# Gated DeltaNet beside its input projection: another order of groups, pauses and conv channels

## The edit

The order of the weight blocks becomes b, a (channels 0 to 3), then for each half of the heads k, v, q and one mixed block with two b and two a tiles (channels 4 and 5 behind the first half, 6 and 7 behind the second), then z. A mixed block is loaded by two transfers of 256 columns for each ring slot instead of one of 512. Chunk 0 of a half starts behind the v tiles of the half, chunk 1 behind the q tiles. Chunks 1 and 2 get a pause behind `decay` and one behind `lvl0`; chunk 0 loses the one behind `apply`. The waits that count loads and silus follow.

```diff
-BLOCKS = [("b", 0), ("a", 0)] + [("c", o + 4 * hh) for hh in range(2) for o in (8, 16, 0)] + \
-    [("b", 4), ("a", 4), ("z", 0), ("z", 4)]
+BLOCKS = [("b", 0), ("a", 0)]
+for _hh in range(2):
+    BLOCKS += [("c", o + 4 * _hh) for o in (8, 16, 0)] + [("ba", 4 + 2 * _hh)]
+BLOCKS += [("z", 0), ("z", 4)]
...
+        elif kind == "ba":
+            tiles += [("ba"[j // 2], first + j % 2, b, j) for j in range(4)]
+            b += 1
...
+LAST_V = [max(n for n, tl in enumerate(TILES) if tl[0] == "c" and tl[1] // 4 == 4 + hh) for hh in range(2)]
...
+def loads_through(b):
+    return sum(2 if BLOCKS[i][0] == "ba" else 1 for i in range(b % 3, b + 1, 3))
...
-PAUSE_AFTER = {"turn": 1, "apply": 1}
+PAUSE_AFTER = [{"turn": 1}] + [{"turn": 1, "decay": 1, "lvl0": 1, "apply": 1}] * 2
...
-    q, half = 0, -1
+    q = 0
     for c, hh in GROUPS:
-        if hh != half:
-
-            q, half = max(q, 4 * (LAST_C[hh] + 1) + 2), hh
+
+        q = max(q, 4 * ((LAST_C[hh] + 1) if c else (LAST_V[hh] + 2)) + 2)
         for event in delta_events("pe", c):
             if q < len(slots):
                 slots[q] = True
-            q += 1 + PAUSE_AFTER.get(event, 0)
+            q += 1 + PAUSE_AFTER[c].get(event, 0)
...
+FIRST_STEP = LAST_V[0] + 2
...
-                    c0 = FIRST_COLUMN[BLOCKS[b][0]] + P * BLOCKS[b][1]
-                    sp.dma_start(slot[s].rearrange("p (k n) -> p k n", k=4),
-                                 w_in_v[:, 4 * g:4 * g + 4, c0:c0 + 512]).then_inc(slot_full[s], 16)
+                    kinds, first = BLOCKS[b]
+                    wide = 512 // len(kinds)
+                    for i, kind in enumerate(kinds):
+                        c0 = FIRST_COLUMN[kind] + P * first
+                        sp.dma_start(slot[s].rearrange("p (k n) -> p k n", k=4)[:, :, wide * i:wide * (i + 1)],
+                                     w_in_v[:, 4 * g:4 * g + 4, c0:c0 + wide]).then_inc(slot_full[s], 16)
...
-                    pe.wait_ge(slot_full[s], 16 * (b // 3 + 1))
+                    pe.wait_ge(slot_full[s], 16 * loads_through(b))
...
-                    pe.wait_ge(silu_done, QKV // 2 * (hh + 1))
+                    pe.wait_ge(silu_done, QKV // 2 * hh + (12 if c else 8))
...
-                        pe.wait_ge(slot_full[n_k], 16 * SLOT_USES)
+                        pe.wait_ge(slot_full[n_k], 16 * (loads_through(len(BLOCKS) - 3 + n_k // 4) + 1))
...
-                if n > LAST_C[0]:
+                if n >= FIRST_STEP:
```

## What the kernel has to compute

```python
def conformer_conv(glu_a, glu_b, ...):
    y = glu_a * jax.nn.sigmoid(glu_b)
    y = causal_depthwise_conv(y, w_dw) + b_dw      # 31 taps, 1024 channels
    ...                                            # norm by groups of 128, silu

def gated_deltanet(qkv, z, beta_logit, decay_logit, ...):
    qkv = silu(causal_depthwise_conv(qkv, sc_w))   # 4 taps
    q, k, v = ...                                  # 8 heads of 128, q and k normalised
    o = chunk_gated_delta_rule(q, k, v, beta, g)
    o = o * rsqrt(mean(o * o) + EPS) * norm_g
    return o * silu(z)

def chunk_gated_delta_rule(q, k, v, beta, g):
    gc = cumsum(g)
    decay = exp(where(incl, gc[:, None] - gc[None, :], -inf))
    a_mat = where(strict, (kb @ k.T) * decay, 0) + eye
    u, w = triangular_solve(a_mat, [vb, kb * exp(gc)])
    intra = (q @ k.T) * decay
    # from chunk to chunk, with the state s of each head
    v_new = u - w @ s
    o = (q * exp(gc)) @ s + intra @ v_new
    s = s * g_last + k_dec.T @ v_new
```

## The kernel as it stood

| | before |
|---|---|
| median of 3 runs | 1597.41 us (1595.76 to 1597.69) |
| profiled execution | 1596.7 us, span 1594.8 us |
| PE busy | 1542.3 us (97%) |
| DVE busy | 558.9 us (35%) |
| ACT busy | 248.4 us (16%) |
| POOL busy | 53.4 us (3%) |

### Profiler output for the unedited kernel

The page is one execution under the profiler, slowest core; times in us unless marked ns, Lnnn a source line. Parts: engine busy times, 40 slices in busy tenths (PEclk is TensorE's granted clock), DMA queues, the critical chain, the costliest instruction groups (busy, mean ns, idle before and its releaser), DMA issues.

```text
span 1594.8 us, 19630 instructions
## 1 busy us (share of the span) xinstructions
PE 1542.3 (97%) x8083; PEld 842.4 (53%) x8083; DVE 558.9 (35%) x1150; ACT 248.4 (16%) x494; POOL 53.4 (3%) x57
## 2 busy tenths in 40 slices
PE   8999989898989999999999999999999999999997
PEld 6878777777767444444344344344344344344432
DVE  2675334435888502313213212222222221321323
ACT  2024433421111201200000000000000100100003
POOL 0000020202120000000000000000000000000000
PEclk9999999999999999999999999999999999999999
DMA  9634333023232416799999999999999999999995
GB/s 351 203 134 145 106 106 107 27 80 106 106 106 76 189 41 276 293 373 427 428 429 429 429 427 428 428 430 428 427 429 428 429 429 429 427 428 428 429 429 205
DMA packets 65350, 479.50 MB, mean 301 GB/s; under 512 B 11377, under 2 KB 11906, under 8 KB 37762
## 3 DMA queue, kind: packets, MB, share of 16 engines
q1 hardware_dynamic: 65008, 478.55, 73.1%
q10 hardware_dynamic: 290, 0.23, 0.1%
HBM read 476.66 MB, written 2.10 MB: 300 GB/s over the span
## 4 chain that ended last, share of the span: by engine, by line
PE 71%; DMA 20%; DVE 6%; ACT 1%; issue 1%; SPq 1%; POOL 0%; ACTq 0%; DVEq 0%
DMA ring<-in_w_up_dram 19%; PE bank L691 19%; PE bank L1017 19%; PE bank L1040 9%; PE bank L1087 7%; PE bank L839 7%; PE bank L982 2%; DVE region_m L1609 1%; PE bank L1033 1%; DVE region_m L1640 1%; PE bank L760 1%; PE bank L777 1%; SPq L555 1%; DVE region_h L1564 0%; PE bank L654 0%
## 5 line engine op out<-in xcount | busy, mean ns | idle before, releaser
L1017 PE MATMUL bank<-ring,region_m 128*64 128x512 f32 x2048 | 456.2, 596 | 7.9 <-DMA ring<-in_w_up_dram 7.9
L691 PE MATMUL bank<-region_u,ring 128*128 128x272 f32 (+1 forms) x1536 | 375.1, 397 | 0.0
L691 PEld LDWEIGHTS bank<-region_u,ring 128*128 128x128 f32 x1536 | 285.5, 191 | 55.5 <-issue 0.9
L1017 PEld LDWEIGHTS bank<-ring,region_m 128*64 128x64 f32 x2048 | 141.4, 137 | 283.4 <-issue 262.9
L1040 PE MATMUL bank<-region_qy,region_s 128*64 128x512 f32 x992 | 218.2, 592 | 0.5 <-issue 0.5
L1040 PEld LDWEIGHTS bank<-region_qy,region_s 128*64 128x64 f32 x992 | 71.7, 137 | 141.1 <-issue 141.1
L1848 DVE TENSOR_TENSOR region_s<-region_s,bank 64x512 f32<-64x512 f32 x32 | 22.1, 691 | 349.6 <-ACT region_s L1353 349.6
L1864 DVE TENSOR_TENSOR region_h<-region_h,bank 128x512 f32<-128x512 f32 x128 | 88.0, 688 | 78.8 <-PE bank L1087 78.8
L982 PEld LDWEIGHTS bank<-region_m,region_u 128*128 128x128 f32 x960 | 108.4, 192 | 12.2 <-issue 12.2
L1087 PE MATMUL bank<-region_m 128*128 128x512 f32 x256 | 114.8, 600 | 0.0
L982 PE MATMUL bank<-region_m,region_u 128*128 128x128 f32 x960 | 111.2, 277 | 0.0
(11 more groups left out here) (269 smaller groups left out, 907.4 us busy)
## 6 DMA issues: line engine op xcount, KB each, us to landing
ring<-in_w_gate_dram SPq DMA_DIRECT2D x63, 2048.0 KB, 12.2
ring<-in_w_up_dram SPq DMA_DIRECT2D x63, 2048.0 KB, 16.7
region_qy<-in_w_down_dram SPq DMA_DIRECT2D x62, 2048.0 KB, 15.6
ring<-in_w_in_dram SPq DMA_DIRECT2D x48, 1024.0 KB, 7.2
ring<-in_w_out_dram SPq DMA_DIRECT2D x12, 1024.0 KB, 5.1
region_qy<-in_w_out_dram SPq DMA_DIRECT2D x4, 1024.0 KB, 11.4
ring<-in_w_down_dram SPq DMA_DIRECT2D x2, 2048.0 KB, 26.5
region_qy<-in_x_dram SPq DMA_DIRECT2D x2, 1024.0 KB, 7.1
```

The source lines that it names most:

```text
L691: last = mm(banks[n % 2][:, 0:width], slot[s][:, 512 * k + P * j:512 * k + P * (j + 1)], uT[:, 4 * g + k, T - width:T], start=g == k == 0, ...
L1017: last = mm(banks[x_][CAP * v:CAP * (v + 1), :], uTe[:, 4 * g + k, CAP * x_:CAP * (x_ + 1)], w_gu[v][:, k0:k0 + 512], start=g == k == 0, s ...
```

## Measured

About level: a run takes 0.37% less time than it did.

The kernel after took 1590.53 us (median of 7 runs, 1589.58 to 1592.38) where the kernel before took 1597.41 us in 7 runs beside it: the ratio is 0.9963, with a 95% interval from 0.9952 to 0.9975. That is 6 to 7 us faster, and 1585 us was forecast, within 1579 to 1592: the time lies inside the range, the gain is about half of the 12.4 us that were expected.

The account below looks back on a forecast made before the run. TensorE was taken to set the projection stage's time, its idle time reaching the end: 1597.4 us less 14.5 us of filled waits plus 2 us for level-update waits gave 1585 us, expected between 1579 and 1592 us.

Parts of the forecast that it names:

- Idle time there reaches the end: Projection stage: TensorE sets its time over 48 tiles of four quarters, and every idle microsecond there moves the end.
- The mask waits: First level's transposes waiting for GpSimd's mask, 7.8 us over four 128-token groups: a second quarter leaves roughly 0.1 us per group.
- The early start of the 16-token groups: 16-token groups start beside tiles that depend on nothing of theirs, freeing quarters; the last step still falls inside the last tile.
- The right-hand side: Second level's products waiting for VectorE, 8.8 us over four 128-token groups: a second quarter leaves roughly 0.4 us per group.
- The order is free, and the pauses bring the gain: Projection stage: added quarters at both waits take about 14.5 us off; no cost was counted for the early group start.
- The level updates would get worse by 2 us: Beside the z tiles, where VectorE nearly paces: TensorE's 4.6 us of waits for level updates may grow, allowed for with 2 us.

## Review

### Why the gain was half of the forecast

The forecast said that TensorE's idle time in the projection stage reaches the end of the kernel, that a free quarter behind `decay` and one behind `lvl0` of each 128-token group would fill 14.5 of 16.6 us of waits, that some 2 us would be given back elsewhere, and that the rest of the change is free. The mask is GpSimd's product that TensorE's part of `lvl0` needs, the right-hand side is VectorE's part of `lvl0`, a level update is VectorE's part of one of the levels behind it; taps are the operations of the 31-tap convolution, two of them to each quarter.

**Idle time there reaches the end: right.** TensorE's waits of this stage went from 25.6 us (7.8 for the mask, 8.8 for the right-hand side, 5.1 for level updates, 2.2 for the output's scaling, 1.7 for the last gate) to 18.2 us (2.4, 8.5, 2.4, 2.2, 2.7), 7.4 us less. Some 2 us of that were lost again to stretches at 1.2 GHz, 5.07 us are left in the output projection at 525 us, and the two profiled executions differ by 4.7 us at their end. The medians are 6.9 us apart, the ratio is 0.9963 (0.9952 to 0.9975).

**The mask waits: right but for the 16-token groups.** In the four 128-token groups 7.8 us became 0.3 us. The early start of the 16-token groups, taken to be free because the q tiles need nothing of them, costs 1.1 us in each. In the trace of the first of them ScalarE stands between: it silus a tile and loads two tables around it (1.28 us each) before it comes to its part of `decay`, which the mask needs.

**The right-hand side: the step that failed.** The forecast left 0.4 us of wait per group. Measured were 0.3 and 0.3 us in the chunk 1 groups, and 3.1 and 4.7 us in the chunk 2 groups, where the waits had been 2.2 and 2.3 us: 8.5 us in all instead of 1.6. This is the main cause of the missing half. The right-hand side alone takes VectorE 3.8 us, about as long as the two quarters that TensorE has to fill (3.6 to 3.8 us), so all of the time by which VectorE begins it late becomes a wait. In the chunk 1 groups VectorE's queue was empty. In chunk 2, with a pause behind `decay`, `lvl0` falls on the first quarter of a tile, and in VectorE's program two pairs of taps (4.33 us for four) and the own work of the tile that has just ended (a short convolution of 2 us or a z gate of 3 us) now come before the right-hand side. In the last group that is 7.3 us of work, begun only 3.3 us before TensorE's part was done; VectorE came 4.2 us late, in the other group 2.8 us. The forecast had counted the quarters on TensorE and not what stands in VectorE's queue. The Trainium skill ("PSUM — Partial Sum Buffer", Engine vs sequencer instructions) says that VectorE's queue is strictly first in, first out; the trace agrees: TensorE's input was there at about 449.4 us and the right-hand side began at 453.63, right behind the gate. It was tested from both sides. Without taps in the two quarters between `decay` and `lvl0` the kernel took 1583.8 us, ratio 0.9924, a gain of 12 us; with the tile's own work put behind `lvl0` it took 1586.01 us, ratio 0.9938. In both the two long waits fell to 1.2 to 1.4 us. That the first of these gains is what had been forecast for the change is partly chance: the waits for the mask and the right-hand side fell by 11.1 us there and not by 14.5, those for level updates fell by 2.1 us where 2 us more were forecast, and the one for the last z gate grew by 1.8 us.

**The 1.2 GHz stretches: missing from the forecast.** Some waits cost more than themselves. Behind those of 3.1, 4.7 and 2.7 us the next products took about 1.5, 2.2 and 1.7 us longer than the same work elsewhere; before, two such places, behind waits of 2.2 and 3.0 us, cost about 3.2 us together, so 2.2 us of the gain went that way. The length of the wait alone does not tell which: behind another wait of 2.2 us in the kernel before the 16 small products took their usual 0.68 us. The granted clock was 0.72 of full speed in the 12 us that hold the end of the longest wait and 1.00 in the next 12, so a part of the first was at 1.2 GHz.

**The order is free, and the pauses bring the gain: wrong as a sum of parts.** One thing that the order was to do it did: with the pauses in the old order the last step falls behind the last tile, and TensorE waits 3.8 us there. But the new order with the old pauses took 1606.95 us (ratio 1.0066), the old order with the new pauses 1597.79 us (1.0015), both together 0.9963. In the place that was followed up, what decides is which tile's work stands between two dependent steps in VectorE's queue. The order alone with its second half started one quarter later, in the very slots of the kernel before, took 1597.71 us (1.0013): 9 us for one quarter, with the channels and the blocks unchanged. A wait for the mask went from 3.6 to 2.0 us by it, because a z gate no longer stood ahead of `decay`. That the pauses were worth 16 us in the new order's slots and nothing in the old one's would fit this, but is not shown: the new order in the old slots was not run with the new pauses.

**The level updates would get worse by 2 us: wrong in sign.** They went from 5.1 to 2.4 us. That the moved channels did it is not shown: with the taps of channels 4 to 7 held until tile 36, as before the change, the kernel took 1590.14 us, and its waits for level updates were 3.4 us, still less than 5.1.

Open is how the 10 us of the order alone divide. Its waits from 345 us on were 6.2 us longer than with the second half one quarter later, and the rest of the 9 us between these two runs lies in slower stretches and behind this stage and was not followed up.

### What to carry to other kernels

Where engines work through fixed programs, a pause on the waiting engine only helps if the engine that it waits for has that much less ahead of the answer: write down for each answer what stands before it in that engine's queue, filler and tile work alike, and what the answer itself takes, and compare the sum with the time until the waiting engine runs out of work. Put filler behind an answer that is due, not ahead of it; holding back four operations of filler in each of two places was worth as much here as the whole change (6.7 and 6.9 us). And when slots are shifted, even by one, check again at each step which tile's work now falls in between, since one quarter moved the time by 9 us.

### What the hardware showed that was not expected

The taps beside GpSimd's masks were slow. Four taps took 4.33 us (starting at 446.06 us) while GpSimd ran its three mask products of 1.27 to 1.46 us, and 1.66 us with GpSimd idle:

```profile
440.15 1.66 DVE L1623 SCALAR_TENSOR_TENSOR region_m<-region_qy,cols,region_m 128x256 f32<-128x256 f32 x4
...
444.85 0.69 DVE L1549 TENSOR_TENSOR region_h<-region_h,small 128x512 f32<-128x512 f32 x1
445.46 0.68 DVE L1552 TENSOR_TENSOR region_h<-region_h,bank 128x512 f32<-128x512 f32 x1
445.62 1.27 POOL L1989 TENSOR_TENSOR region_s<-region_h,masks 128x512 f32<-128x512 f32 x1 [37.17 <-DVE region_h L1549]
```

The shortest tap of the whole run took 386 ns and the longest 1496 ns, 1.1 us more. The product at 445.46 us, one of whose inputs is a PSUM bank, took its usual 0.68 us beside the first mask. In the run without taps it was the gate's first operation that was stretched there, 0.98 us instead of 0.28. The Trainium skill ("SBUF — State Buffer", SBUF: two separate sides) says that a VectorE operation with two SBUF inputs and a GpSimd operation that reads SBUF exclude each other for a whole instruction; the trace agrees with it for the taps. GpSimd's second and third product took 1.46 and 1.45 us there, 1.27 us in a group where VectorE ran no taps. So 2.7 of the 7.3 us in VectorE's queue come from running beside GpSimd, in the very place where the answer was due. By these numbers VectorE would have been 1.5 us late instead of 4.2 without them, an estimate; no run tried it.
